# One block for the first half of a two-model kernel: attention, routing and experts merged, the first expert tile gathered by matmuls

### What does this kernel compute?

```python
x = x + diff_attention(rmsnorm(x, norm_mix), ...)
x = x + hier_moe(rmsnorm(x, norm_ffn), ...)
# diff_attention
q, k, v = split(x @ w_in)                    # q, k: rmsnorm per head of 64
p = softmax(q k' - slope * dist), two maps per head
o = rmsnorm((p0 - lam * p1) @ v, subln) * (1 - lambda_init)
y = o @ w_out
# hier_moe
g_sel = argmax(xt @ w_group + b_group)       # one of 4 groups
top_v, top_i = top_k(softmax(logit_e of that group), 2)
h = silu(xt @ w_gate[e]) * (xt @ w_up[e]) * combine
y = sum over e of h @ w_down[e]
```

### What was edited?

The blocks of the first half become one. The weight ring now serves both halves and keeps its slots; the first half's projections are jobs of it. The norm's factor is no longer applied ahead of the projection: the product takes the unscaled input, and VectorE multiplies by the factor as it empties the bank (for values, in the turned copy). The head's sub-norm runs inside the next round. The output projection of chunks 0 to 2 begins with the heads that are done while the last head is in its softmax. The router's logits and the transposes into rows are made beside the output projection, before the token's scale is known. The scale goes into the list of slots and is applied in the SiLU and in the combine weight. The first expert tile is put together by matmuls of the rows with a 0/1 matrix, and expert 0's weights are loaded during attention, since tile 0 is expert 0's. The other tiles are gathered as before, after the list has come back.

```diff
+class FirstNorms(Norms):
+
+
+    def __init__(self, c, st, place):
+        super().__init__(c, st, place)
+        self.landed = [st.sem(f"h_in{g}") for g in range(4)]
+
+    def load(self, sp, g):
+        sp.dma_start(self.c.h[:, 2 * g:2 * g + 2, :], self.c.a["xT"][:, 2 * g:2 * g + 2, :]).then_inc(self.landed[g], 16)
+
+    def have(self, eng, k, m):
+        if k == 0:
+            eng.wait_ge(self.landed[m // 2], 16)
+        else:
+            eng.wait_ge(self.added, 8 * (k - 1) + m + 1)
+
...
+        for r in range(9):
+            attend, go = r > 0, r < 8
+            if attend:
+                pe.wait_ge(self.q_ok, r)
+                pe.wait_ge(self.k_ok, r)
+                scores(ORDER[:4])
+            if go:
+                project(r, 0, None if r else x_ready)
+            else:
+                pe.wait_ge(self.o_ok, 6)
+                fill(0, range(6), True)
+            if attend:
+
+                pe.wait_ge(self.shifted, 8 * (r - 1) + 1)
+                scores(ORDER[4:6])
+                pe.wait_ge(self.shifted, 8 * (r - 1) + 2)
+                scores(ORDER[6:])
+            if r == 0:
+                self.norms.mean(pe, 0)
+            if go:
+                project(r, 1)
+                help_fm(r, 0)
+            else:
+                fill(1, range(6), True)
+            if r == 0:
+                self.norms.columns(pe, 0)
+            if r > 1:
+                mean_o(r - 1)
+            if attend:
+                pe.wait_ge(self.normed, 4 * r)
+                turn()
+            if go:
+                if r:
+                    help_fm(r, 1)
+                emit_wait(pe, self.v_ok, r)
+                project(r, 2)
+                if not r:
+                    help_fm(r, 1)
+            else:
+                pe.wait_ge(self.v_ok, 8)
+            if attend:
+                emit_wait(pe, self.o_log, r - 1)
+                values(r)
+            if go:
+                turn_v(r)
+        pe.wait_ge(self.o_ok, 7)
+        fill(2, range(5), True)
+        mean_o(8)
+        fill(2, (5, 6), False)
+        fill(0, (6,), False)
+        fill(1, (6,), False)
+        pe.wait_ge(self.o_ok, 8)
+        for m in range(3):
+            mm = ring.multiply(pe, self.o0 + m, c.bank(4 + m), o, [(7, 7)], False, True)
+            ring.done(mm, self.o0 + m)
+
+    def scalar_prepare(self, act):
+        act.wait_ge(self.dotted, 2)
...
+        def evacuate(r, i):
+            ring.wait_used(dve, self.job(r, i))
+
+            emit_wait(dve, (self.q_ok, self.k_ok)[i], r)
+            nc.vector.tensor_tensor(raw[:, i, :], c.bank(4 + i), rs[:, :], ALU.mult)\
+              .then_inc((self.q_raw, self.k_raw)[i], 1)
+
+        def finish(r, i):
+            dve.wait_ge((self.q_half, self.k_half)[i], r + 1)
+            dst, gain = ((buf["qT"], buf["qgain"][:, 0:1]), (buf["kT"], c.p("kg")))[i]
+
+            emit_wait(dve, self.scored, 6 * r)
+            nc.vector.scalar_tensor_tensor(out=dst[:, :], in0=raw[:, i, :], scalar=gain, in1=tmp[:, i, :],
+                                           op0=ALU.mult, op1=ALU.mult).then_inc((self.q_ok, self.k_ok)[i], 1)
...
+        def whole_o(n):
+            dve.wait_ge(self.o_half, n)
+            dve.wait_ge(self.o_raw, n)
+            nc.vector.scalar_tensor_tensor(out=oraw[:, :], in0=oraw[:, :], scalar=buf["ogain"][:, 0:1], in1=osq[:, :],
+                                           op0=ALU.mult, op1=ALU.mult).then_inc(self.o_whole, 1)
...
+        pe.wait_ge(self.w_in, 16)
+        for m in range(3, DC):
+
+            pe.wait_ge(self.norms.added, m - 2)
+            mm = ring.multiply(pe, self.j0 + m, self.bank(m), (buf["o_high"], buf["o_low"]), [(j, j) for j in range(DC)],
+                               True, True)
+            ring.done(mm, self.j0 + m)
+            if m == 3:
+                chunk(0)
+            chunk(m - 2)
+        chunk(6)
+        chunk(7, rows=False)
+        pe.wait_ge(self.norms.summed, 14)
+        for tt in range(TT):
+            mm = nc.tensor.matmul(c.ps[:, 7, 8 * tt:8 * tt + 1], self.norms.ssum[:, P * tt:P * tt + P],
+                                  c.k("inv_d")[:, 0:1], start=True, stop=True)
+        mm.then_inc(self.squares, 1)
+        pe.wait_ge(self.lg_copied, 1)
+        for tt in range(TT):
+            mm = nc.tensor.transpose(c.ps[:, 3, 32 * tt:32 * tt + 20], buf["lgT"][0:20, P * tt:P * tt + P],
+                                     c.k("ident")[0:20, 0:20])
+        mm.then_inc(self.lg_turned, 1)
+        turn(7)
+
...
+    def read(self, sp):
+        sp.wait_ge(self.listed, 16 * 8)
+        sp.dma_start(self.c.slots[:, 0:24, :], self.c.a["plist"].rearrange("(t p) x -> p t x", p=P))\
+          .then_inc(self.back, 16)
...
+        def place_x():
+
+            pe.wait_ge(self.route.found, 1)
+            pe.wait_ge(self.route.out.rowed, 8)
+            rows, C = buf["rows"], buf["C"]
+            for half in range(2):
+                for j in range(4):
+                    at = 512 * half + P * j
+                    for tt in range(TT):
+                        mm = nc.tensor.matmul(c.ps[:, half, P * j:P * j + P], rows[:, tt, at:at + P], C[:, tt, :],
+                                              start=(tt == 0), stop=(tt == TT - 1))
+                mm.then_inc(self.turned, 1)
+
...
+    def vector_first(self, dve):
+        for k in range(2, 5):
+            self.rest(dve, 0, k)
...
+                norms.load(sp, 0)
+                sp.dma_start(c.param[:, :], a["params"]).then_inc(p_in, 16)
+                ring.load(sp, 0)
+                for g in range(1, 4):
+                    norms.load(sp, g)
+                ring.load(sp, 1)
+                sp.dma_start(c.const[:, :], a["consts"]).then_inc(k_in, 16)
+                ring.load(sp, 2)
+
+                def apart(sp):
+                    sp.dma_start(a["plist"], a["empty"]).then_inc(c.list_empty, 16)
+                    route.load(sp)
+
+                def spread(sp):
+
+                    sp.dma_start(a["relrows"], bass.AP(a["relE"].tensor, 0, [[640, 8], [0, P], [1, 640]]))\
+                      .then_inc(c.rel_spread, 16)
+
+                diff.sync(sp, {2: apart, 3: spread, 5: lambda sp: experts.load(sp, 0, 0, None, expert=0)})
+                for m in range(3, 6):
+                    ring.load(sp, at["o"] + m)
+                ring.wait_used(sp, at["o"] - 1)
+                experts.load(sp, 0, 4, None, expert=0)
+                experts.load(sp, 0, 8, None, expert=0)
+                for m in range(6, DC + 6):
+                    ring.load(sp, at["o"] + m)
+                out.store(sp)
+                route.read(sp)
+                experts.sync(sp)
...
+            @block.vector
+            def _(dve):
+                g = c.p("g_mix")
+                nc.vector.memset(c.eps[:, :], EPS).then_inc(filled, 1)
+                nc.vector.memset(c.zero[:, :], 0.0).then_inc(filled, 1)
+                dve.wait_ge(p_in, 16)
+                for m in range(DC):
+                    norms.low(dve, 0, m, g)
+                diff.vector_dots(dve)
+                for m in range(DC):
+                    norms.accumulate(dve, 0, m, buf["sqt"])
+                diff.vector_lambda(dve)
+                diff.vector(dve)
+                out.vector(dve)
+                route.vector(dve)
+                experts.vector_first(dve)
+                route.vector_sort(dve)
+                experts.vector(dve)
...
+                sp.wait_ge(c.cleared, 1)
...
+                pool.sem_inc(c.cleared, 1)
...
-        stage_load(c)
-
-        with ExitStack() as outer:
-            c.o = parts(outer, "o1", DC)
-            (o,) = tensors(outer, ("o1_whole", [P, DC, T], F32))
-            with ExitStack() as inner:
-                c.qgain, c.neglam = tensors(inner, ("qgain", [P, 1], F32), ("neglam", [P, 1], F32))
-                x = parts(inner, "x1", DC)
-                wt = Weights(c, inner, "diff")
-                with Stage(nc, "diff_ahead") as st:
-                    stage_norm(c, "norm1", c.p("g_mix"), x, o, ahead=weights_ahead(c, st, wt, a["w_da"]))
-                    stage_diff_prepare(c)
-                c.o, split = (o, None), c.o
-                stage_attention(c, "diff", "diff", 8, wt, a["w_da"], x, 0, bias=a["alibi"])
-                c.o = split
-            with Stage(nc, "out_ahead1") as st:
-                half = FirstHalf(c, st, "da_out", a["w_da_out"], DC)
-                stage_subln(c, o, c.o, half.load)
-                stage_back(c, "da_out", a["w_da_out"], c.o, DC, half)
-        with ExitStack() as outer:
-            c.slots, c.tiles = tensors(outer, ("slots", [P, 25, 4], I32), ("tiles", [1, 25], I32))
-            with ExitStack() as inner:
-                (c.xn,) = tensors(inner, ("x2_whole", [P, DC, T], F32))
-                stage_norm(c, "norm2", c.p("g_ffn"), None, c.xn)
-                stage_route(c)
...
+        with Stage(nc, "weights") as st:
+            ring = Ring(c, st, keep, "ring", jobs)
```

(162 more changed lines are left out.)

1702 lines of the change are left out of this document (756 added, 946 removed).

### What did one profiled run look like?

One profiled execution on the slowest core, in us unless ns is written; L12 is line 12 of the kernel. 1 busy time (PEld: TensorE's weight loads), 2 busy tenths in 40 slices (PEclk: granted clock), 3 DMA queues, 4 the chain that ended last, 5 costly groups with the idle time before them and its releaser, 6 DMA issues.

```text
span 2033.8 us, 24450 instructions
## 1 busy us (share of the span) xinstructions
PE 1823.8 (90%) x8322; PEld 1441.8 (71%) x8322; DVE 1066.1 (52%) x1822; ACT 921.4 (45%) x1578; POOL 784.9 (39%) x415
## 2 busy tenths in 40 slices
PE   3999957469999949998999999999999999999996
PEld 1677645457777736666778888888777788888884
DVE  3333343259999945887455555512334555555212
ACT  3455542058777723444444444422345654444321
POOL 2222110136676633233334444444344244444441
PEclk7999978579999978999999999999999999999998
DMA  4222111189999942221122322333232032232331
GB/s 153 80 72 72 42 42 44 42 311 356 363 365 354 342 166 84 67 84 52 63 67 91 102 93 96 96 96 101 98 125 84 25 110 94 95 103 92 94 98 58
DMA packets 67985, 252.82 MB, mean 124 GB/s; under 512 B 12961, under 2 KB 16162, under 8 KB 55354
## 3 DMA queue, kind: packets, MB, share of 16 engines
q1 hardware_dynamic: 62682, 243.26, 34.8%
q0 software_dynamic: 5216, 8.42, 1.1%
HBM read 248.47 MB, written 15.29 MB: 130 GB/s over the span
## 4 chain that ended last, share of the span: by engine, by line
PE 50%; ACT 2%; DVE 1%; issue 0%; POOL 0%; DVEq 0%; ACTq 0%
PE ps L195 15%; PE ps L197 15%; PE ps L196 15%; PE ps L1785 1%; PE ps L1798 1%; PE ps L1808 1%; ACT prob L1918 1%; PE ps L1836 1%; ACT probT L1925 0%; PE ps L1816 0%; DVE selb L2425 0%; DVE m L2424 0%; POOL ring_wl L1553 0%; PE ps L1831 0%; DVE fo L2700 0%
## 5 line engine op out<-in xcount | busy, mean ns | idle before, releaser
L1553 POOL TENSOR_TENSOR ring_wl<-ring_w,ring_wh 128x1024 fp32r<-128x1024 f32 (+1 forms) x197 | 466.2, 2368 | 748.1 <-ACT ring_wh L1545 748.1
L195 PE MATMUL ps<-x_high,ring_wh 128*128 128x512 f32 x1064 | 423.5, 398 | 1.1 <-POOL ring_wl L1553 1.1
L197 PE MATMUL ps<-x_high,ring_wl 128*128 128x512 f32 x1064 | 415.7, 391 | 0.0
L196 PE MATMUL ps<-x_low,ring_wh 128*128 128x512 f32 x1064 | 415.4, 390 | 0.0
L1545 ACT CAST ring_wh<-ring_w 128x1024 fp32r<-128x1024 f32 (+1 forms) x197 | 201.8, 1027 | 203.4 <-PE ps L197 189.2
L195 PEld LDWEIGHTS ps<-x_high,ring_wh 128*128 128x128 f32 x1064 | 200.7, 189 | 51.7 <-issue 9.6
L196 PEld LDWEIGHTS ps<-x_low,ring_wh 128*128 128x128 f32 x1064 | 200.8, 189 | 43.0 <-issue 2.4
L197 PEld LDWEIGHTS ps<-x_high,ring_wl 128*128 128x128 f32 x1064 | 200.4, 188 | 42.4
L2189 ACT ACTIVATE acc<-ps,param 128x512 f32<-128x512 f32 x88 | 68.6, 779 | 172.1 <-DVE ps L2209 172.1
L195 PE MATMUL ps<-hid_high,ring_wh 128*128 128x512 f32 x352 | 136.9, 389 | 0.0
L196 PE MATMUL ps<-hid_low,ring_wh 128*128 128x512 f32 x352 | 136.9, 389 | 0.0
(11 more groups left out here) (321 smaller groups left out, 3495.3 us busy)
## 6 DMA issues: line engine op xcount, KB each, us to landing
ring_w<-in_w_ff_up SPq DMA_DIRECT2D x88, 512.0 KB, 3.5
moe_wg<-in_w_gate SPq DMA_DIRECT2D x32, 1024.0 KB, 6.8
moe_wu<-in_w_up SPq DMA_DIRECT2D x32, 1024.0 KB, 7.4
moe_wd<-in_w_down SPq DMA_DIRECT2D x32, 1024.0 KB, 7.4
ring_w<-in_w_ff_down SPq DMA_DIRECT2D x32, 448.0 KB, 3.4
diff_w<-in_w_da SPq DMA_DIRECT2D x24, 512.0 KB, 5.3
ring_w<-in_w_ff_down SPq DMA_DIRECT2D x16, 512.0 KB, 3.5
ring_w<-in_w_rel SPq DMA_DIRECT2D x12, 512.0 KB, 3.5
```

Of the source, the lines that this page charges most:

```text
L195: mm(out, wh, xh, start=start, stop=False)
L196: mm(out, wh, xl, start=False, stop=False)
L197: return mm(out, wl, xh, start=False, stop=stop)
L1553: self.c.nc.gpsimd.tensor_tensor(self.low[s][:, 0:k, :], self.slab[s][:, 0:k, :], self.high[s][:, 0:k, :].bitcast(F32), ALU.subtract).then ...
```

### How long did it take before?

| what | us |
|---|---|
| device time, median of three runs (2032.19 to 2036.45) | 2035.76 |
| the profiled execution, its own time | 2035.7 |
| its span in the trace | 2033.8 |
| TensorE busy over the span | 1823.8 |
| TensorE busy in 250 to 290 us (end of attention, sub-norm) | 15.95 |
| TensorE busy in 340 to 420 us (second norm, routing, first gather) | 29.57 |
| TensorE busy in 740 to 760 us (from experts to the second half) | 1.24 |

### What did the forecast say?

TensorE was taken to bound the whole kernel, idling in the first 790 us between successive stages. Savings of 25, 28, 25, 17.5 and 3 us against 4 us more gave about 95 us less: 1941 us, range 1912 to 1968.

### Faster or slower?

Run time went down by 4.8%.

The changed kernel takes 1937.39 us (median of four runs, 1935.67 to 1939.23) against 2036.11 us before: the ratio is 0.9519, with a 95% interval of 0.9503 to 0.9536, so 98.7 us less. The forecast was 1941 us. The profiled execution took 1936.05 us, with a span of 1934.2 us. TensorE is busy for 1799.9 us of it.

What follows compares the result with a forecast made beforehand.

Steps and rivals of the forecast that it cites:

- hand-over: Passage to the second half: weights already split, against more semaphores to clear, 3 us less.
- attention rounds: Rounds of 25 us: VectorE and ScalarE take more work, an estimated 0.5 us a round, 4 us more.
- start: Before the first projection product: factor applied behind it, some 5 MB at 310 GB/s, about 18 us, 25 us less.
- end of attention: Last head's softmax: output products fill it, normalisation of seven heads moves into the rounds, 28 us less.
- The slower outcome: Attention: longer VectorE and ScalarE chain stretches each of eight rounds by 13 us, giving 2045 us; chance of slower 0.03.
- Norm and routing: Last output product to first expert weight transfer: 70 us become 45, small VectorE steps and list writes stay, 25 us less.
- The expert loop: Expert tiles: paced by VectorE together with DMA engines at 0.97 and 360 GB/s; 17.5 us less.
- early weights: Expert loop: one tile's 6.3 MB of weights come during attention, at 360 GB/s 17.5 us less.

### Why was the prediction right, and where its sum was not?

The main cause: TensorE, which runs almost the same number of products in both kernels, no longer stands idle at the seams between the stages of the first half. Cut at the same events, the two traces differ by 99.6 us of span. Three seams shrank by 102.05 us together: 24.95 us before the first product, 22.10 us from attention to the end of the output projection, and 55.00 us from there to the second expert tile. The hand-over to the second half gave 4.50 us back. In the three seams TensorE's idle time fell from 112.7 to 41.4 us, which is 71.3 of the 102.05. The other 30.8 us are busy time. Part of it moved into the attention rounds, where TensorE is now busy for 11.5 us more, and part goes with the granted clock, which rose from 0.88 to 1.00 of full speed over the second seam and from 0.62 to 0.78 over the third; no run separated these.

The forecast's terms, each cut where it was forecast:

| term | forecast, us less | measured, us less |
|---|---|---|
| start | 25 | 24.95 |
| end of attention, to the end of the output projection | 28 | 22.10 |
| from there to the first weight transfer behind the list | 25 | 40.6 |
| from that transfer to the last expert product | 17.5 | 15.1 |
| hand-over | 3 | -4.50 |
| attention rounds | -4 | -0.15 |
| second half | 0 | 1.45 |
| sum | 94.5 | 99.6 |

- **The start** was put at 25 us less, with the first product at about 18 us, because the product would wait for no norm factor. It came at 16.75 us, when the constants had landed. With the first product alone held back until the factor was known, it came at 28.02 us and the kernel took 1948.90 us, 11.5 us more. So applying the factor behind the product is worth 11.3 us of the 24.95. The rest is put down to loading, norm and preparation no longer following one another as blocks, which no run tried alone. That the term fits so closely is partly luck: before, the first product stood at 41.70 and not at 44 us, and the forecast's 5 MB at 310 GB/s are 16.1 and not 18 us.
- **The end of attention** was put at 28 us less, because output products of the finished heads fill the last head's softmax and most of the sub-norm moves into the rounds. It gave 22.10 us, but this stretch now also holds router products that stood behind the projection before. With these put back behind the whole projection, at the same total time, it took 40.04 us, 30.0 us less than before. So the mechanism and its size were right; what the forecast priced at nothing is that the work moved beside the projection takes its own 7.9 us there. With no output products beside the last head's softmax the kernel took 1950.07 us, so the fill is worth 12.7 us. The other 17.3 us belong to the sub-norm inside the rounds, to the earlier weights and to the clock, which no run separated.
- **The attention rounds** were charged 4 us for the work moved onto VectorE and ScalarE. VectorE's busy time there did rise, from 76.03 to 112.45 us, but the stretch took 221.85 us against 221.70, with 61 more matmuls of TensorE in it: VectorE was busy for half of the stretch and had room. The slower outcome, rounds longer by 13 us each, did not occur.
- **Norm and routing** were put at 25 us less, from 70 to 45 us between the last output product and the first weight transfer behind the list. The 70 us were misread: the events stand at 333.4 and 411.79 us, not at 338 and 408, so it was 78.4 us. It fell to 37.8 us, 40.6 less; 7.9 of these only moved into the projection, so 32.8 us are left. The way from the last output product to the logits fell from 33.6 to 5.9 us, and to 13.5 us with logits and rows behind the whole projection, at the same total time (1937.11 us). So hiding this work beside the projection, which the forecast counted on, is worth nothing. The second norm, a wait of 9.0 us for router weights and products at a granted clock of 0.50, the 1.2 GHz level, are no longer there. The step that was wrong is that the small steps from the logits to the list's read would stay: they fell from 38.8 to 29.2 us, 9.6 us less.
- **The expert loop** is where the mechanism failed. It was read as paced by VectorE together with the DMA engines, because these were busy for 0.97 of it at 360 GB/s, and the gain of early weights was priced as 6.3 MB over that rate, 17.5 us. That 15.1 us were measured is luck, since the weight stream does not set the pace. With 1.8 of 6.3 MB per tile left out, the loop from the second tile on took 294.48 us, against 295.45 us. With expert 0's weights loaded behind the list, the transfers there ran at 410 GB/s over 20 us; in the loop their queue waits 148.6 us of 255 for VectorE's subtractions to release the slabs. So the high DMA share was a result of the pace, not its cause, and a busy share alone did not tell what limits the stretch. VectorE is busy for 255.00 of 255 us and waits for nothing, while TensorE is busy for 243.74 and waits 11.0 us for VectorE. That points to VectorE, but no run took work from it.
- **What the first tile's special path buys,** then, is not fewer bytes in a stream that sets the pace, but an earlier start: weights and rows are there without the list, so tile 0's products run while the list travels, and the way from the list's read to the second tile fell from 36.5 to 18.7 us. It needs both parts. With tile 0 gathered through the list as before, its weights still early, the second tile began 15.0 us later and the kernel took 1950.44 us, 13.1 us more. With the weights loaded behind the list, the rows still placed by matmuls, ScalarE waited 28.4 us for the first of them, the second tile began 13.7 us later and the kernel took 1948.97 us, 11.6 us more; an estimated 7 us of this at most is due to a rounding order on ScalarE that this edit brought. In both the loop behind that was as long as ever (294.7 us).
- **The hand-over** had the wrong sign: 3 us less was forecast, for weights that are already split and against more semaphores to clear, and it took 4.50 us more. The term that was too small is the clears. The first half now holds all its semaphores to its end, and the second half's first load waits 7.1 us until GpSimd has cleared them; with each cleared twice the wait was 14.0 us, and TensorE's wait at the hand-over grew by 7.1 us. Without the 7.1 us the stretch would be some 2.6 us shorter than before, an estimate close to the forecast.

So the total, 1937.39 us against 1941, came out so close partly by luck: routing gave 15.6 us and the attention rounds 3.9 us more than forecast, and the end of attention gave 5.9 us, the hand-over 7.5 us and the early weights 2.4 us less.

### What carries over to other kernels?

Cut both traces at the same events of the engine that limits them, and price a change by the seams that it closes: here 102 us in three seams, while everything between them kept its length. Work that moves across a cut takes its time on the other side, so ask of each cut what crossed it. A DMA share near 1 does not prove that transfers set the pace; look at what the issuing queue waits for, or leave out some bytes. When stages are merged, the semaphores that each stage cleared for itself come due at one place, so clear them where the clearing engine has time.

### What did the runs show of the hardware?

Clearing the first half's semaphores once more on GpSimd lengthened the wait behind it by 6.9 us. The code allocates 104 of them, so an estimate is 66 ns for each.

In the loop two equal VectorE subtractions have different durations. Groups of VectorE in 400 to 476 us of the kernel after (line, operation and shapes, count, busy us, mean ns):

```profile
L1913 DVE TENSOR_TENSOR one_moe_wl<-one_wd,one_moe_wh 128x1024 fp32r<-128x1024 f32 x8 | 27.0, 3415 | 0.0
...
L1913 DVE TENSOR_TENSOR one_moe_wl<-one_wg,one_moe_wh 128x1024 fp32r<-128x1024 f32 x17 | 19.7, 1210 | 0.0
...
406.20 5.81 POOL L1913 TENSOR_TENSOR one_moe_wl<-one_wd,one_moe_wh 128x1024 fp32r<-128x1024 f32 x2
```

Those on the down weights, which run while GpSimd subtracts two pieces of its own (the last line, from GpSimd's timeline), take 3415 ns, those on the gate weights, which do not, 1210 ns. With only an eighth of the down weights' columns loaded per tile the first were 3416 ns, so it is not the bytes transferred. A busy share of 1.00 can thus hold time lost to another engine: in 345 to 600 us 28 such subtractions took 3336 ns each, and at 1210 ns each VectorE would have been busy for an estimated 60 us less. The Trainium skill, page "SBUF — State Buffer", section "SBUF: two separate sides", says that VectorE and GpSimd share one pair of ports by an exclusive lock, which a VectorE operation with two SBUF inputs contends for with a GpSimd operation that reads SBUF, and that transfers do not contend with engines; both agree with these rows, though no run here took GpSimd's share away.

With expert 0's weights loaded behind the list, the transfers ran at 410 GB/s over 20 us, at a DMA share of 1.00. The Trainium skill, page "DMA: Bandwidth & Descriptors", section "Bandwidth", names about 358 GB/s as what the memory side gives one core, and 425 GB/s for one large transfer with the neighbouring core idle; by the first figure the loop's 360 GB/s would look like the limit, and the measurement decides that it is not.
